# Softmax-merge factors on GpSimd, and other slots for copies and weight differences in a pooling-and-attention encoder

**Profiler page.** How to read it: one execution, slowest core, us unless ns; L and a number is a source line. 1 busy time by engine, 2 the same in 40 slices (tenths; PEclk the granted TensorE clock), 3 DMA queues, 4 the chain that set the end, 5 groups by cost and what they waited for, 6 DMA issues and landing times.

```text
span 1680.2 us, 23792 instructions
## 1 busy us (share of the span) xinstructions
PE 1656.5 (99%) x8294; PEld 1404.1 (84%) x8294; DVE 1148.6 (68%) x1962; ACT 837.6 (50%) x1948; POOL 269.6 (16%) x292
## 2 busy tenths in 40 slices
PE   8999999999999999999999999999999999999999
PEld 8888888778888878888888888888888889999877
DVE  5885677677985687586868356774468336666575
ACT  6453333432441463475655246573456268885453
POOL 2000000004312100141423013240023000004440
PEclk9999999999999999999999999999999999999999
DMA  6133333484411424332332414332334646767774
GB/s 191 51 125 127 123 102 101 151 321 155 175 49 52 143 103 145 106 120 83 125 117 84 155 61 155 107 114 88 125 112 140 230 165 220 251 212 228 256 264 156
DMA packets 146276, 243.12 MB, mean 145 GB/s; under 512 B 17264, under 2 KB 55152, under 8 KB 145136
## 3 DMA queue, kind: packets, MB, share of 16 engines
q1 hardware_dynamic: 141264, 224.31, 39.9%
q10 hardware_dynamic: 4896, 17.30, 2.8%
HBM read 161.75 MB, written 79.82 MB: 144 GB/s over the span
## 4 chain that ended last, share of the span: by engine, by line
PE 91%; DVE 4%; DMA 2%; issue 1%; ACT 1%; SPq 0%; ACTq 0%; POOL 0%; DVEq 0%
PE pair L1186 26%; PE pair L1188 26%; PE pair L1187 26%; PE pair L1509 4%; PE pair L1481 3%; PE pair L1439 3%; PE pair L1489 2%; DMA ubuf<-diff_spill 1%; DMA raw<-in_pool_w_out_dram 1%; PE pair L1207 1%; DMA xs<-in_x_dram 0%; DMA raw<-in_pool_w_in_dram 0%; DVE w L1586 0%; DVE w L1669 0%; DVE hTl L1757 0%
## 5 line engine op out<-in xcount | busy, mean ns | idle before, releaser
L1186 PE MATMUL pair<-w,turnh 128*128 128x512 f32 x640 | 249.0, 389 | 0.0
L1187 PE MATMUL pair<-w,turnh 128*128 128x512 f32 x640 | 249.0, 389 | 0.0
L1188 PE MATMUL pair<-w,turnl 128*128 128x512 f32 x640 | 249.0, 389 | 0.0
L1186 PE MATMUL pair<-w,hTh 128*128 128x512 f32 x544 | 214.0, 393 | 2.2 <-DVE xs L1675 2.2
L1188 PE MATMUL pair<-w,hTl 128*128 128x512 f32 x544 | 212.0, 390 | 0.0
L1187 PE MATMUL pair<-w,hTh 128*128 128x512 f32 x544 | 211.7, 389 | 0.0
L2591 ACT ACTIVATE both<-pair 128x512 f32<-128x512 f32 x160 | 94.3, 592 | 177.8 <-PE pair L1188 166.9
L2089 DVE TENSOR_TENSOR both<-pair,both 128x512 f32<-128x512 f32 x120 | 81.5, 686 | 112.0 <-PE pair L1188 111.4
L2602 ACT ACTIVATE dump<-both 128x128 f32<-128x128 f32 x384 | 119.4, 311 | 64.0 <-DVE both L2089 51.4
L1186 PEld LDWEIGHTS pair<-w,turnh 128*128 128x128 f32 x640 | 120.1, 188 | 25.0
L1187 PEld LDWEIGHTS pair<-w,turnh 128*128 128x128 f32 x640 | 120.1, 188 | 25.0
(11 more groups left out here) (241 smaller groups left out, 3819.1 us busy)
## 6 DMA issues: line engine op xcount, KB each, us to landing
part_spill<-both SPq DMA_DIRECT2D x160, 256.0 KB, 3.6
both<-part_spill SPq DMA_DIRECT2D x22, 1024.0 KB, 6.6
raw_z<-in_att_w_in_dram SPq DMA_DIRECT2D x20, 1024.0 KB, 5.3
raw<-in_pool_w_in_dram SPq DMA_DIRECT2D x32, 512.0 KB, 5.7
raw<-in_att_w_in_dram SPq DMA_DIRECT2D x10, 1024.0 KB, 6.2
raw_u<-in_att_w_in_dram SPq DMA_DIRECT2D x10, 1024.0 KB, 5.7
diff_spill<-ubuf SPq DMA_DIRECT2D x16, 512.0 KB, 2.6
stage<-gate_spill SPq DMA_DIRECT2D x16, 512.0 KB, 6.1
```

What stands on the lines that cost most here:

```text
L1186: nc.tensor.matmul(out, lh, rh, start=first, stop=False, skip_group_check=onto)
L1187: nc.tensor.matmul(out, lh, rl, start=False, stop=False, skip_group_check=onto)
L1188: return nc.tensor.matmul(out, ll, rh, start=False, stop=last, skip_group_check=onto)
```

**Timings so far.**

| what | value |
|---|---|
| median of 3 runs | 1683.63 us (1682.88 to 1683.65) |
| the profiled execution | 1682.04 us |
| its span | 1680.2 us |
| TensorE (PE) busy | 1656.5 us, 99% |
| VectorE (DVE) busy | 1148.6 us, 68% |
| ScalarE (ACT) busy | 837.6 us, 50% |
| GpSimd (POOL) busy | 269.6 us, 16% |
| mean granted TensorE clock | 1.00 |

**Reference program.**

```python
for g, (window, dil) in enumerate(ATT_GROUPS):
    q = rotary(rms_norm(qkv[:, :, g, 0], q_norm[g]), pos, ROPE_DIM, ROPE_THETA)
    k = rotary(rms_norm(qkv[:, :, g, 1], k_norm[g]), pos, ROPE_DIM, ROPE_THETA)
    o, lse = dilated_window_attention(q, k, qkv[:, :, g, 2], dil, window // (2 * dil))
    outs.append(o); lses.append(lse)
weights = jax.nn.softmax(jnp.stack(lses, axis=0), axis=0)
o = jnp.einsum('gbsh,gbshe->bshe', weights, jnp.stack(outs, axis=0))
y = o.reshape(B, S, ATT_WIDTH).astype(h.dtype) * jax.nn.silu(gate)
return y @ w_out          # added to x by the caller
```

**Patch.**

- The second half of the factors (`factors`: three products with the sums, two additions, the reciprocal, the scaling) moves from VectorE to GpSimd, between the rows that GpSimd merges. There the reciprocal is a square and a power of -0.5.
- `take_u` moves from slot 3 of the step after to slot 1 of the second step after; for the eight steps of chunk (half 0, group 2), steps 24 to 31, it moves from ScalarE to VectorE.
- The turn of a gated row and its high half (`turn_gated`, `y_high`) move from slot 1 to slot 2, the turn ahead of that slot's output product.
- The last eight high halves of the output weights (`out_high`), and the low halves or differences that go with them (`out_low`), get other slots, some two to a slot; the loads of the last two weights come a step earlier.

```diff
@@ -523,13 +523,16 @@
-        OUT_SPLITS = {HALF * (8 + v) + 3: v for v in range(2 * HALF)}
-        OUT_SPLITS.update({HALF * t + h: 2 * HALF + v for v, (t, h) in enumerate(
-            ((40, 3), (41, 1), (41, 3), (42, 1), (43, 1), (43, 3), (44, 1), (44, 3)))})
+        OUT_HIGHS = {HALF * (8 + v) + 3: v for v in range(2 * HALF)}
+        OUT_HIGHS.update({HALF * t + h: 2 * HALF + v for v, (t, h) in enumerate(
+            ((40, 0), (40, 2), (40, 3), (41, 1), (42, 2), (42, 3), (43, 1), (43, 3)))})
+        OUT_LOWS = {HALF * (8 + v) + 5: (v,) for v in range(2 * HALF)}
+        OUT_LOWS.update({HALF * 41: (8, 9), HALF * 41 + 2: (10, 11), HALF * 43: (12, 13), HALF * 44: (14,),
+                         HALF * 45: (15,)})
+        OUT_LOADS = {2: (0,), 3: (1,), 10: (2,), 12: (3,), 14: (4,), 16: (5,), 41: (6,), 42: (7,)}
...
@@ -550,6 +553,7 @@
+        ON_VECTOR = range(TB * CHUNKS.index((0, NA - 1)), TB * CHUNKS.index((0, NA - 1)) + TB)
         ON_POOL = range(TB + 4)
@@ -1159,6 +1163,35 @@
+            pooled = [0]
+
+            def link(ins):
+                pooled[0] += 1
+                ins.then_inc(pool_merged, 1)
+                pool.wait_ge(pool_merged, pooled[0])
+
+            def factor_places(i):
+
+                half, first, n = FACTOR_SETS[i]
+                at = slice(first, first + n)
+                return half, first, n, at, [st0[:, half, at], st1[:, half, at], stat[:, last_chunk(half), at]]
+
+            def factors(i):
+
+                half, first, n, at, s = factor_places(i)
+                pool.wait_ge(f_exp, i + 1)
+                for g in range(NA):
+                    last = nc.gpsimd.tensor_tensor(fden[:, g, at, :], fac[:, g, at, :], s[g][:, :, 1, :], ALU.mult)
+                link(last)
+                link(nc.gpsimd.tensor_tensor(fmin[:, at, :], fden[:, 0, at, :], fden[:, 1, at, :], ALU.add))
+                link(nc.gpsimd.tensor_tensor(fmin[:, at, :], fmin[:, at, :], fden[:, 2, at, :], ALU.add))
+                link(nc.gpsimd.tensor_tensor(fmin[:, at, :], fmin[:, at, :], fmin[:, at, :], ALU.mult))
+                link(nc.gpsimd.tensor_tensor(fmin[:, at, :], fmin[:, at, :], neg_half[:, :].unsqueeze(1).to_broadcast(
+                    [P, n, HALF]), ALU.pow))
+                f = fac[:, :, at, :].rearrange("p g b h -> p g (b h)")
+                nc.gpsimd.tensor_tensor(f, f, fmin[:, at, :].rearrange("p b h -> p (b h)").unsqueeze(1).to_broadcast(
+                    [P, NA, n * HALF]), ALU.mult).then_inc(f_ready, 1)
...
@@ -1166,18 +1199,25 @@
-                nc.gpsimd.tensor_tensor(y4, y4, fac[:, 2, b, :].unsqueeze(2).to_broadcast([P, HALF, HD]),
-                                        ALU.mult).then_inc(pool_merged, 1)
+                link(nc.gpsimd.tensor_tensor(y4, y4, fac[:, 2, b, :].unsqueeze(2).to_broadcast([P, HALF, HD]),
+                                             ALU.mult))
                 pool.wait_ge(u_weighed, m + 1)
                 for g in range(2):
-                    pool.wait_ge(pool_merged, 3 * m + g + 1)
-                    nc.gpsimd.tensor_tensor(y, y, u[:, g, :], ALU.add).then_inc(pool_merged, 1)
-                pool.wait_ge(pool_merged, 3 * m + 3)
+                    link(nc.gpsimd.tensor_tensor(y, y, u[:, g, :], ALU.add))
                 pool.wait_ge(uin[u_place(m)[0]], 16 * 3 * u_place(m)[1])
                 nc.gpsimd.tensor_tensor(y, y, gate[u_place(m)[0]], ALU.mult).then_inc(y_pooled, 1)
 
-            for m in ON_POOL:
+            factors(0)
+            for m in range(TB):
                 merge_rows(m)
+            factors(1)
+            merge_rows(TB)
+            factors(2)
+            merge_rows(TB + 1)
+            merge_rows(TB + 2)
+            factors(3)
+            merge_rows(TB + 3)
+            factors(4)
@@ -1554,10 +1594,10 @@
+                if h == 2 and row_at(t, 1) is not None:
+                    turn_gated(row_at(t, 1))
                 if projected(t, h):
                     project_out(*projected(t, h))
-                if h == 1 and row_at(t, 1) is not None:
-                    turn_gated(row_at(t, 1))
                 if h == 0 and t + 1 < NSTEP:
                     turn_queries(t + 1)
@@ -2161,6 +2201,14 @@
+            def take_u(t):
+
+                b = t % TB
+                dve.wait_ge(pv_done, HALF * (t + 1))
+                if t == ON_VECTOR.start:
+                    dve.wait_ge(u_evac, t)
+                nc.vector.tensor_copy(v_rows[1][b // 4][:, b % 4, :], value_bank(t)[:, :]).then_inc(u_evac, 1)
@@ -2174,19 +2222,6 @@
...
-            def factors(half, first, n):
-                at = slice(first, first + n)
-                s = [st0[:, half, at], st1[:, half, at], stat[:, last_chunk(half), at]]
-                dve.wait_ge(f_exp, FACTOR_SETS.index((half, first, n)) + 1)
-                for g in range(NA):
-                    last = nc.vector.tensor_tensor(fden[:, g, at, :], fac[:, g, at, :], s[g][:, :, 1, :], ALU.mult)
-                link(last)
-                link(nc.vector.tensor_tensor(fmin[:, at, :], fden[:, 0, at, :], fden[:, 1, at, :], ALU.add))
-                link(nc.vector.tensor_tensor(fmin[:, at, :], fmin[:, at, :], fden[:, 2, at, :], ALU.add))
-                link(nc.vector.reciprocal(fmin[:, at, :], fmin[:, at, :]))
-                f = fac[:, :, at, :].rearrange("p g b h -> p g (b h)")
-                nc.vector.tensor_tensor(f, f, fmin[:, at, :].rearrange("p b h -> p (b h)").unsqueeze(1).to_broadcast(
-                    [P, NA, n * HALF]), ALU.mult).then_inc(f_ready, 1)
@@ -2245,16 +2280,16 @@
+                if h == 1 and t - 2 in ON_VECTOR:
+                    take_u(t - 2)
                 if h == 0 and t in FACTORS:
                     factor_terms(*FACTORS[t])
                 if h == 2 and row_at(t, 1) is not None:
                     y_low(row_at(t, 1))
                 if row_at(t, 0) is not None:
                     merge(row_at(t, 0), h)
-                if h == 3 and t in FACTORS:
-                    factors(*FACTORS[t])
-                if n - 2 in OUT_SPLITS:
-                    out_low(OUT_SPLITS[n - 2])
+                for v in OUT_LOWS.get(n, ()):
@@ -2676,6 +2711,8 @@
                 c, b = t // TB, t % TB
                 act.wait_ge(pv_done, HALF * (t + 1))
+                if t == ON_VECTOR.stop:
+                    act.wait_ge(u_evac, t)
@@ -2732,12 +2769,12 @@
-                if h == 3 and 1 <= t <= NSTEP:
-                    take_u(t - 1)
+                if h == 1 and 2 <= t <= NSTEP + 1 and t - 2 not in ON_VECTOR:
+                    take_u(t - 2)
                 if h == keys_head(t) and t + TB < NSTEP:
                     take_keys(t // TB + 1, t % TB)
-                if n in OUT_SPLITS:
-                    out_high(OUT_SPLITS[n])
+                if n in OUT_HIGHS:
+                    out_high(OUT_HIGHS[n])
```

More of the change, by code:

```diff
@@ L525, in encoder_program @@
         STAT_LOADS = {TB + 4: (0, 0), 2 * TB + 4: (0, 1), 3 * TB + 4: (1, 0), 5 * TB + 1: (1, 1)}
-        OUT_SPLITS = {HALF * (8 + v) + 3: v for v in range(2 * HALF)}
-        OUT_SPLITS.update({HALF * t + h: 2 * HALF + v for v, (t, h) in enumerate(
-            ((40, 3), (41, 1), (41, 3), (42, 1), (43, 1), (43, 3), (44, 1), (44, 3)))})
+        OUT_HIGHS = {HALF * (8 + v) + 3: v for v in range(2 * HALF)}
[5 more added lines that the diff above has]
+        OUT_LOADS = {2: (0,), 3: (1,), 10: (2,), 12: (3,), 14: (4,), 16: (5,), 41: (6,), 42: (7,)}
         def keys_head(t):
             return 3 if (NCHUNK - 2) * TB < t < (NCHUNK - 1) * TB - 1 else 2
-        OUT_LOADS = {2: (0,), 3: (1,), 10: (2,), 12: (3,), 14: (4,), 16: (5,), 42: (6,), 43: (7,)}
         def u_place(m):
@@ L2253, in _ @@
                     merge(row_at(t, 0), h)
-                if h == 3 and t in FACTORS:
-                    factors(*FACTORS[t])
-                if n - 2 in OUT_SPLITS:
-                    out_low(OUT_SPLITS[n - 2])
+                for v in OUT_LOWS.get(n, ()):
+                    out_low(v)
         @block.scalar
```

**Estimate beforehand.** TensorE was taken to bound the kernel nearly everywhere, with ScalarE the limit from 1487 to 1514 us. Gains of 1.5 + 0.7 + 0.6 + 2 = 4.8 us gave 1678.8 us, between 1675.0 and 1683.0.

**After the run.** Change in run time: +0.16%.

The changed kernel is slower: 1685.38 us median (1684.48 to 1686.58, 20 runs) against 1682.89 us (1681.71 to 1684.27, 20 runs), a ratio of 1.0016 with a 95% interval of 1.001 to 1.0022, or 2.5 us. Its profiled execution took 1686.42 us, with a span of 1684.6 us.

What follows compares the result with a forecast made beforehand.

Steps and rivals of the forecast that it cites:

- 1.5 us from eight copies that leave ScalarE: Half 0, group 2 chunk, 1487 to 1514 us: ScalarE is the limit; moving eight finished-row copies to VectorE gives 1.5 us.
- 0.7 us at the head of the next chunk: Next chunk's head: a copied row and the keys behind it hold TensorE in two waits; the later copy saves 0.7 us.
- 0.6 us for the first factor set: Head of the next chunk: the first factor set leaves VectorE, which gives 0.6 us.
- About 2 us from the later sets and the weights' differences: 1585 to 1640 us: three factor sets leave VectorE, weight differences move under output products; 2 us, about half TensorE's idle time.
- GpSimd's power: Price of factors on GpSimd: 1.6 us for a two-row set's 8 columns, 5.2 us for the first's 32, mostly hidden.
- The late factors: Strongest way to a slower end: VectorE and ScalarE wait for factors ahead of TensorE's copies, 1689 us; slower had chance 0.07.
- The last rows without heads: End of the kernel, rows with no heads beside them: they stay as they are.

**Why the prediction was wrong.**

The prediction was 1678.8 us, 4.8 us faster than the 1683.6 us measured for the kernel before at that time, with a range up to 1683.0 us; the changed kernel took 1685.38 us against 1682.89 us, 2.5 us slower. Parts of a microsecond are read below from the traces, counted from the first score minimum of the attention's step 1; by that count the changed kernel is 2.51 us behind.

**The main cause was no term of the sum at all.** The change moves the turn of a finished row on TensorE (four transposes), and its high half on ScalarE, from slot 1 to slot 2 of a step, where VectorE already makes the low half. Turn, high half and low half, a chain over three engines that had two slots, then run in one. VectorE takes its work in order: it stood for 1.47 us in step 42 until ScalarE had made the high half, the copy of the next head's probabilities came that much later, and TensorE waited for 1.40 us, against 0.28 us before. That move alone, made in the kernel before, cost 2.11 us in the trace (median 1685.39 against 1683.11 us); put back in the changed kernel it gave 1.13 us of the 2.51. Part of its cost was that VectorE stood there: with the low half moved a slot further on, the long waits for the probabilities at the ends of steps 41, 42 and 45 (0.85, 1.40 and 1.29 us) were gone but for 0.18 us, and the kernel was 1.37 us further ahead at step 46 (after that its last rows waited for the low half, and as a whole it took 1693.03 us). The first of the three is not the move's alone: two weights' differences that the change puts into the same slot take 1.28 us of VectorE ahead of the copy, and with the move alone in the kernel before that wait was 0.18 us. Another part, read from the traces, is 0.44 us in each of steps 47 and 48, where the turn no longer fills the time in which VectorE adds an output product to the residual. The prediction does not mention the move, though the diff shows it; it put it at nothing and gave no reason.

Putting the turn back gave less than moving it had cost, because with factors on GpSimd the rows that GpSimd gates come later (the first 2.6 us and the tenth 3.9 us later than with the factors back on VectorE): with the turn in slot 1 TensorE waits 2.7 us for these two. In the changed kernel the later slot hides that wait, and TensorE's wait for the probabilities is 6.2 us in place of 2.2 us. So the parts do not add up to shares: with the turn and the copies of rows both put back, 1.40 of the 2.51 us were gone.

**1.5 us from eight copies that leave ScalarE: wrong in sign.** ScalarE was busy for 97% of that stage, and that was read as the limit. But the stage does not wait for ScalarE's total; it waits for one chain: minimum on VectorE, exponential and keys' copy on ScalarE, and on TensorE the turn of the next queries, which needs the PSUM bank that the keys' copy frees. The copy, 0.69 us on VectorE between two minima, lengthened that chain: ScalarE stood for 0.51 us until the minimum was there, steps 27 to 30 took 3.60 us each instead of 3.48 us, and 1.05 us were lost by the start of the next chunk. With the copies back on ScalarE, in their new slot, 0.48 us of that came back, but only 0.10 us at the end of the kernel; the other 0.57 us stayed, where the copy stands ahead of the keys' copy in ScalarE's order.

**0.7 us at the head of the next chunk and 0.6 us for the first factor set: the mechanisms were right, and something else took the gain.** TensorE's two waits for the keys' copy behind a copy of rows, 0.7 us together, are not in the trace after. Without VectorE's small operations step 32 lost 1.21 us of its lateness, twice the 0.6 us of the sum. Then the first row needed factors that GpSimd had not finished: VectorE stood for 1.07 us, TensorE for 0.71 us. With the factors back on VectorE the kernel was 0.36 us better at step 36.

**About 2 us from the later sets and the weights' differences: half of it at best.** With the turn in slot 2, factors on GpSimd are worth 1.05 us from step 36 to the end, as putting them back on VectorE showed. With the turn and the copies put back, the factors on GpSimd and the differences together gained 0.09 us over the same stretch, in which TensorE waited 1.7 us for the tenth row. The new slots of the differences were not run by themselves.

**What held.** GpSimd's power was estimated at 1.6 us for 8 columns and 5.2 us for 32, from 607 ns for one and 1051 ns for four; it took 1.64 and 5.42 us. The late factors, named as the way to a slower end at 1689 us, are in the trace, but cost 0.36 us net at the first set and no more than they gave at the later ones while the turn was in slot 2. (The prices named for that way, 3 us for the first set and 1 us for each of four later ones, add up to 7 us and 1690.6 us, not 1689 us.) The end came out slower for another reason than the one named. The last rows without heads stayed as they were: from the 22nd output product to the 32nd and last the changed kernel stays between 2.47 and 2.50 us behind.

**What stays open.** With the copies back on ScalarE the kernel was 0.49 us ahead of the changed one at step 36 and 0.10 us at the end; 0.23 us of that went in step 36, and what took it was not followed. Turn and factors were not put back together, so what the factors on GpSimd give with the turn in slot 1 is not known by itself. That the turn was a filler in steps 47 and 48 is read from the waits on either side of it; VectorE's standing for the high half comes after the copy that TensorE waits for in these two steps, but no run took the two apart.

**What to carry to other kernels.**

Where engines run in order in slots, ask of each moved operation who in the same slot waits for it and what stands behind that wait: here a hand-over across three engines needed its two slots, though none of its operations took over 0.7 us. An engine that is busy for 97% of a stage is not shown to be the limit until a wait ends with the operation that is to be moved; here the chain ran through other operations of that engine. And a small operation between a wait and a copy may be filler: moving it into "free" time elsewhere bares the wait that it covered.

**What the runs showed of the hardware.**

GpSimd and VectorE held each other up where both read two tensors from SBUF. In the changed kernel VectorE's scaling of 128x1024 took 2.36 us where it mostly took 1.22 us, beside a 128x512 product of GpSimd; and two 128x8 products of GpSimd behind it took 1.79 us together where the first such pair took 0.37 us (VectorE, then GpSimd):

```profile
1618.16 2.36 DVE L2236 TENSOR_TENSOR both<-both,fac 128x1024 f32<-128x1024 f32 x1
```
```profile
1618.13 1.30 POOL L1208 TENSOR_TENSOR turn<-turn,both 128x512 f32<-128x512 f32 x1
1619.39 1.79 POOL L1184 TENSOR_TENSOR fden<-fac,st 128x8 f32<-128x8 f32 x2
```

VectorE's 2.36 us are about GpSimd's remaining 1.27 us and then its own 1.2 us, so it looks as if one waited for the other to end, and not as if both went at half speed. The Trainium skill, page "SBUF — State Buffer", section "Terms", says that the port pair that these two engines share is held for a full instruction and that the loser blocks fully; these rows agree.
